# A two-layer hybrid backbone on one core: the gated projection of one mixer group produced channel-major, and the router of the mix stage reading the un-normed sum

**Profile.** How to read it: one execution, slowest core, us unless ns; L and a number is a source line. 1 busy time by engine, 2 the same in 40 slices (tenths; PEclk the granted TensorE clock), 3 DMA queues, 4 the chain that set the end, 5 groups by cost and what they waited for, 6 DMA issues and landing times.

```text
span 2843.3 us, 41184 instructions
## 1 busy us (share of the span) xinstructions
PE 2575.4 (91%) x15516; PEld 1743.6 (61%) x15516; DVE 1277.2 (45%) x2737; ACT 578.8 (20%) x1202; POOL 785.1 (28%) x844
## 2 busy tenths in 40 slices
PE   5999989999899499999969998999999965999994
PEld 2555566665565287787635556566655534887783
DVE  2555545556775612211125554555577744212222
ACT  1333222212111111111123332221122110111111
POOL 0000024444542023333300000434464411333332
PEclk8999999999899599999979999999999976999997
DMA  7433322122543778778643333212153335788774
GB/s 274 167 117 119 107 99 76 58 75 80 201 140 108 284 256 300 276 272 307 194 154 104 115 120 107 88 64 76 64 187 132 141 136 195 273 289 295 274 272 150
DMA packets 225928, 479.55 MB, mean 169 GB/s; under 512 B 27822, under 2 KB 81790, under 8 KB 223358
## 3 DMA queue, kind: packets, MB, share of 16 engines
q1 hardware_dynamic: 205214, 421.07, 41.4%
q0 software_dynamic: 14336, 37.76, 5.4%
q10 hardware_dynamic: 6240, 18.87, 1.8%
HBM read 394.54 MB, written 83.12 MB: 168 GB/s over the span
## 4 chain that ended last, share of the span: by engine, by line
PE 78%; DVE 10%; issue 4%; DMA 3%; ACT 2%; POOL 1%; SPq 1%; POOLq 0%; DVEq 0%; ACTq 0%
PE bank L823 22%; PE bank L854 18%; PE bank L864 8%; PE bank L830 7%; PE bank L907 6%; DVE work L1515 5%; PE bank L794 5%; PE bank L1012 3%; ACT work L1227 2%; PE bank L870 2%; PE bank L922 1%; PE bank L1146 1%; DMA work<-x_d 1%; DVE work L1969 1%; DVE work L1966 1%
## 5 line engine op out<-in xcount | busy, mean ns | idle before, releaser
L823 PE MATMUL bank<-work 128*128 128x512 f32 (+1 forms) x1728 | 737.3, 574 | 23.0 <-ACT work L1227 12.6
L823 PEld LDWEIGHTS bank<-work 128*128 128x128 f32 x1728 | 318.6, 192 | 339.6 <-issue 303.1
L854 PEld LDWEIGHTS bank<-work 128*128 128x128 f32 x4096 | 511.0, 192 | 16.5 <-issue 16.5
L854 PE MATMUL bank<-work 128*128 128x144 f32 x4096 | 512.3, 288 | 2.0 <-DVE work L1515 2.0
L1515 DVE TENSOR_TENSOR work<-work 128x256 f32<-128x256 f32 (+3 forms) x629 | 362.4, 605 | 203.2 <-PE bank L1012 105.2
L1227 ACT ACTIVATE work<-bank 128x256 f32<-128x256 f32 (+3 forms) x620 | 238.6, 424 | 887.7 <-PE bank L854 331.7
L1227 ACT ACTIVATE work<-work 128x256 f32<-128x256 f32 (+3 forms) x247 | 169.1, 685 | 839.8 <-DVE work L1515 515.5
L1515 DVE TENSOR_TENSOR work<-bank,work 128x144 f32<-128x144 f32 (+2 forms) x218 | 90.1, 420 | 522.4 <-ACT work L1227 515.3
L794 PE MATMUL bank<-cst,work 128*128 128x128 f32 (+2 forms) x1376 | 189.1, 286 | 115.5 <-DVE work L1985 37.4
L2238 POOL DMA_INDIRECT x_d<-work x128 | 168.1, 1313 | 438.4 <-DVE work L1752 409.1
L907 PE MATMUL bank<-work 128*128 128x512 f32 x576 | 260.7, 606 | 4.9 <-ACT work L1227 3.0
(11 more groups left out here) (160 smaller groups left out, 2191.5 us busy)
## 6 DMA issues: line engine op xcount, KB each, us to landing
work<-in_w_gate_dram SPq DMA_DIRECT2D x32, 2048.0 KB, 8.4
work<-in_w_up_dram SPq DMA_DIRECT2D x32, 2048.0 KB, 13.4
work<-in_w_down_dram SPq DMA_DIRECT2D x32, 2048.0 KB, 11.2
work<-in_w_ada_dram SPq DMA_DIRECT2D x32, 1024.0 KB, 5.9
work<-sum_d SPq DMA_DIRECT2D x18, 1024.0 KB, 5.1
work<-in_w_ada_dram SPq DMA_DIRECT2D x8, 2048.0 KB, 13.1
work<-in_w_in_dram SPq DMA_DIRECT2D x8, 2048.0 KB, 14.4
hT_d<-work SPq DMA_DIRECT2D x18, 512.0 KB, 3.2
```

The source lines that it names most:

```text
L823: mm = pe.matmul(bank[:, bk, 0:w.shape[-1]], h[:, ch, :], w[:, ch, :], start=(ch == 0), stop=(ch == DC - 1))
L854: mm = pe.matmul(bank[:, 4 + f, o:o + CAP_S + CAP_P], w[:, ch, f * P:(f + 1) * P], e_xt[:, ch, :], start=(ch == 0), stop=(ch == DC - 1))
```

**Starting point.**

| | us |
|---|---|
| three runs | 2842.34, 2847.45, 2849.7; median 2847.45 |
| span of the profiled execution | 2843.3 |
| start of layer 0 | 47.6 |
| projection and recurrence, layer 0 / 1 | 336.0 / 342.5 |
| SSD and retention, layer 0 | 343.0 |
| mix stage, layer 0 | 211.8 |
| routing, layer 0 | 56.5 |
| experts, layer 0 | 438.7 |

**Reference program.**

```python
for l in range(DEPTH):                                   # DEPTH = 2
    h = rms_norm(x, norm1_g) * (1 + sc1) + sh1
    q, i, f_f, f_b, g = split(h @ w_in)[HGRN2 part]      # 5 * 256 columns
    q = silu(q) * 64 ** -0.5
    f = lb + (1 - lb) * sigmoid(f_raw)                   # each direction, lb per channel
    key = (1 - lb) * sigmoid(-f_raw)
    o, s = bidirectional_recurrence((q, key, i, log f) of each direction)
    ...                                                  # SSD and retention groups
    x = x + g1 * (concat(y_hg, y_ssd, y_ret) @ w_out)
    h = rms_norm(x, norm2_g) * (1 + sc2) + sh2
    aff = softmax(h @ w_router)                          # 16 experts
    x = x + g2 * expert_choice_ffn(h, aff, ...)          # top 128 (16) tokens of each expert
```

**Change tried.** In the projection stage the query and the forget gates are produced channel-major: a 128x128 block of the weights is stationary and the tile's 128 tokens move (`query_channels`, `forget_channels`); only the value stays token-major, with 256 moving columns (`value_rows`). The ten transposes per tile and their copies are gone. The lower bounds become one number per partition (`lb_cols`), from four turned rows that travel with the other vectors. The outputs and states of a tile move behind the first level of the next tile, the transposes and the modulation of tile t+2 are done in two halves inside tile t (all but the first two tiles' modulation on ACT), and the block pieces stand in other places between the levels. The decay halvings are made one per level. Buffers of query, value, key, decay and `h_ah` become double. The last tile's `z_h[0]` is loaded one tile earlier. In the start of layer 0 the matmuls wait for the first 272 of the constants' 2958 columns only; the mask and the remaining constants are loaded later, and the 512-wide lower bounds and their way through memory are gone.

In the mix stage the router works on the un-normed sum: `router_weights` multiplies the router's weights by the modulation scale once per layer and for each of the two kinds of tile, and the shift becomes a bias row. Per tile, 8 transposes take `r_x1`, DVE and ACT copy one half each, `router` runs with 32 stationary columns in four column strips and 128 moving columns, in the middle of `project(n, 1)`; ACT copies the strips out, one small matmul (`pick`) adds them and turns them, and DVE scales by the second norm and adds the bias. SP arrives at barrier 4 before the last stores have landed; POOL waits for them ahead of its first gather.

```diff
-                for ch in range(DC):
-                    mm = turn(bank[:, ch // 4, (ch % 4) * P:(ch % 4 + 1) * P], p_xn[:, ch * P:(ch + 1) * P])
-                mm.then_inc(sem["p_xT"], 1)
+            def query_channels(h, b):
+
+                for ch in range(DC):
+                    mm = pe.matmul(bank[:, 0, b * P:(b + 1) * P], p_w["A"][:, ch, b * P:(b + 1) * P], h[:, ch, :], start=(ch == 0), stop=(ch == DC - 1))
+                return mm
...
+            def forget_channels(h, b):
+
+                w0 = (b + 2) % 4 * P
+                for ch in range(DC):
+                    mm = pe.matmul(bank[:, 1, b * P:(b + 1) * P], p_w["B"][:, ch, w0:w0 + P], h[:, ch, :], start=(ch == 0), stop=(ch == DC - 1))
+                return mm
...
-                    mm = pe.matmul(bank[:, 1, 0:NE], r_ht[:, ch, :], w_r[:, ch, :], start=(ch == 0), stop=(ch == DC - 1))
+                    g = ch % 4
+                    mm = pe.matmul(bank[32 * g:32 * g + 32, 3, 0:P], r_wr[:, cd, ch, :], r_ht[:, ch, :], start=(ch < 4), stop=(ch >= 4))
                 mm.then_inc(sem["r_lg"], 1)
+
+            def pick(n):
+
+                pe.wait_ge(sem["r_hta"], by("r_hta", n))
+                pe.wait_ge(sem["r_lgc"], before("r_lgc", n))
+                pe.matmul(bank[:, 1, 0:NE], r_l4, cst[:, C_PICK:C_PICK + NE], start=True, stop=True).then_inc(sem["r_lg"], 1)
...
-            def forget(t, n):
+                dve.scalar_tensor_tensor(out=h_q[t % 2], in0=bank[:, 0, 0:256], scalar=HD ** -0.5, in1=h_sq, op0=ALU.mult, op1=ALU.mult)\
+                    .then_inc(sem["p_q"], 1)
+
+            def forget(l, t, n):
                 dve.wait_ge(sem["p_eB"], by("p_eB", n))
-                f, k = h_in[t % 2][:, H_F:H_F + 512], h_in[t % 2][:, H_K:H_K + 512]
-                tt(f, f, h_lb[:, 1, :]).then_inc(sem["p_f"], 1)
-                tt(k, k, h_lb[:, 1, :]).then_inc(sem["p_f"], 1)
+                K, f = h_K[t % 2], h_f[t % 2][:, 0:2, :]
+                K4, f4 = (v.rearrange("p a (b t) -> p (a b) t", b=2) for v in (K, f))
+                tt(K4, K4, bc(lb_cols[:, l, 1, 0:4], P)).then_inc(sem["p_f"], 1)
...
+            def router_weights(nl):
+                ln = Link(dve, "a_diag", nl)
+                ln.i = 4
+                ln(dve.memset(r_wr, 0.0))
+                for cd in range(2):
+                    tt(r_wb[:, cd], w_r[:, :, :], bc(shift2[:, cd, :], NE))
+                    last = tt(r_wr[:, cd, :, 0:NE], w_r[:, :, :], bc(scale2[:, cd, :], NE))
+                ln(last)
...
-                dve.tensor_copy(lg_all[:, t, :], bank[:, 1, 0:NE]).then_inc(sem["r_lgc"], 1)
+                dve.scalar_tensor_tensor(out=lg_all[:, t, :], in0=bank[:, 1, 0:NE], scalar=small[:, 2:3], in1=r_bias[:, int(t > 0), :],
+                                         op0=ALU.mult, op1=ALU.add).then_inc(sem["r_lgc"], 1)
...
+                arrive(sp)
                 for name, k in (("r_xst", l * NT + NT), ("r_nst", l * NT + NT), ("s_out", nl)):
                     sp.wait_ge(sem[name], by(name, k))
                     sp.sem_inc(tick, 1)
-                barrier(sp, l, 4)
+                meet(sp, l, 4)
```

More of the change, by code:

```diff
@@ L110, in shape_constants @@
             c[:, C_SIN + tile * 64 + j * 32:][:, :32] = si * sc
-    for j in range(2):
+    for j in range(NE):
         c[:, C_PICK + j] = i % 32 == j
@@ L1060, in _, with outputs @@
+                def outputs(t, n):
                     pe.wait_ge(sem["h_lc"], by("h_lc", n))
@@ new lines, in _ @@
+                for i in range(1, 5):
+                    grams(t, n, i)
+                    mm = channels_of(z_h[0], i, i + 1)
+                channels_of(z_h[0], 5, 6).then_inc(sem["u_mm"], 1)
+                grams(t, n, 5)
+                pe.wait_ge(sem["z_in"], by("z_in", l * NT + 2))
+                pe.wait_ge(sem["h_oe"], before("h_oe", n))
+                channels_of(z_h[1], 4, 5, 2)
+                grams(t, n, 6)
+                channels_of(z_h[1], 5, 6, 2).then_inc(sem["u_two"], 1)
@@ L1070, in _ @@
+                grams(t, n, 7)
+                pe.wait_ge(sem["u_ev"], by("u_ev", l * NT + 1))
+                channels_of(z_h[1], 0, 2)
+                keys_back(t, n)
+                channels_of(z_h[1], 2, 4).then_inc(sem["u_mm"], 1)
+                outputs(t, n)
+                pe.wait_ge(sem["u_ev2"], by("u_ev2", nl))
+                states(t, n)
                 barrier(pe, l, 2)
```

714 lines of the change are left out of this document (381 added, 333 removed).

**Forecast.** TensorE, busy 91% of the span, was taken to set the pace in middle tiles, transfers at layer 0's start. Terms -31.8 + 1.4 - 13 - 23 - 5 = -71.4 took the span from 2843.3 to 2771.9, median 2776 us; range 2752 to 2812.

**Outcome.** The kernel now needs 3.7% less time.

The changed kernel takes 2740.95 us (median of 4 runs, 2739.36 to 2743.37) against 2847.88 for the kernel before (4 runs beside it); the ratio is 0.9628, 95% interval 0.9614 to 0.9641.

The account below looks back on a forecast made before the run.

Parts of the forecast that it names:

- Middle tiles: Sixteen projection-stage tiles in both layers: 31.6 us each, 505.6 in all, a change of -31.8 us.
- half a dip per tile at 0.8: Middle tiles: half a low-clock dip of 0.8 us kept per tile, raising 31.2 us to 31.6.
- The sum of a tile: Middle tile: 32.57 us at full clock, with work and waits removed and costs added, becomes 31.2 us before the clock allowance.
- Does DVE keep up?: Middle tiles, levels: DVE keeps pace with TensorE, with 0.5 us of slack at the shortest piece.
- That rival: Middle tiles: TensorE waits for the levels, the -31.8 us is lost, 2808 us; chance 0.15.
- no dips at all and all waits gone: Rival, middle tiles: no low clock, 16 x 0.4 + 5 us more gained, 2764 us; chance 0.15.
- that slower case: Rival, middle tiles: weight loads show in 128-column rows at 0.160 us each, 83 us more, 2859; chance 0.03.
- Before the first tile and last tile: Projection stage, both layers: +1.4 us before the first tile; -6.5 us per last tile, -13 in two layers.
- Mix stage: Router and stage end: -4 us over eight tiles, -6 at the end, -11.5 per layer, -23 in two.
- Start: Start of layer 0: 2303 KB fewer ahead of the last slab, 6.9 us, less small DVE steps: -5 us.
- The nine small DVE steps: Start of layer 0: nine dependent DVE steps come in at the end, adding about 1.5 to 2 us.
- All else: Rest of the kernel outside the named stretches: predicted change 0.

**Why the prediction was wrong.**

The side was right, and so were the prices of the work that goes. The step that failed is the sum of the middle tiles: its clock term rests on a mechanism that the runs refute, and its other terms are mis-sized. The forecast missed by 35 us: 19.2 in the middle tiles, 9.6 in the mix stage, 2.5 in the start, 2.3 in the last tiles, 0.2 before the first, less 3.5 elsewhere. The last 4.8 are no work of the kernel: I set the median 4.15 us above the profiled span, as in the kernel before, and here the profiled execution is the slowest of the four and the median lies 0.65 below its span.

- **Middle tiles, -51 for -31.8.** Three errors, worked out from the rows. The clock: "half a dip per tile at 0.8" was 0, 16 x 0.4 = 6.4 us. I reasoned that outputs and states still stand next to the first level, so that a row of small matmuls is left. The runs show that in the changed kernel such a row keeps the clock as long as no idle time stands in it (none of fourteen periods low at 5.2 us; five with 0.50 us of waiting, none with that filled), and the change takes the waits away too. That the waits of 0.27 to 0.60 us were the cause in the kernel before is inferred: no run fills them there. The sum of a tile: 31.2 against 30.72, 7.7 us. In it block G's two pieces take 1.94 us each where they took 2.03, the four transposes of the keys 0.53 for 0.65, the second modulation rows 1.00 for 1.07, and the 18 transposes less 8 are 1.17 rather than 1.1. Nothing of this was in a term of mine. The bookkeeping: I took sixteen full tiles, but the first of each layer has no columns, outputs and states (2.5 us) and the eighth no transposes (0.8); less the waits of 1.08 and 0.54 us that the two first tiles have, this is 5 us. The 128-column rows and the switches went as costed: query and value take 7.5 us for block A's 7.0, the forget gates 7.8 for 7.65, the levels 0.2 more.
- **Does DVE keep up?** Yes: no idle time ahead of a level from the second tile on. That rival had 0.15, and nothing of it shows. The rival "no dips at all and all waits gone" (0.15) is what happened in the middle tiles, and its 2764 was high for the other reasons named here.
- **Weight loads.** In the middle of the tiles 16 rows of 128 columns take 1.88 us ahead of other full matmuls (0.118 each) and 1.98 ahead of a level, where 16 x 0.112 + 0.2 = 1.99 was counted; that slower case did not come.
- **Before the first tile and last tile, +1.2 and -15.3 for +1.4 and -13.** The costs were right: the wait for `hT_d` put back is worth 4.6 us in layer 0 with the slow matmuls behind it, 4.9 in layer 1, where 3.5 + 1.3 stood in the sum. The last tile of layer 1 gave 8.3 us, that of layer 0 7.0, where 6.5 was taken from layer 0's rows; before, the one of layer 1 had the lower granted clock (0.92 and 0.96).
- **Mix stage, -16.0 and -16.6 for -11.5.** The miss is the term of each tile: 1.1 us from router to router in the full tiles, 0.8 in the last three, where I took 0.5, having worked out 0.6 and rounded it down. The strips take 0.57 us (taken: 0.65), `pick` 0.14 (0.25), splitting the projection 0.1 (0.2), and a wait of 0.25 goes that I did not see in the rows. Seven intervals lost 6.8 us. The second tile's wait (-1.9 with its share, predicted -2) and the end (-7.3, where 7 was worked out and 6 taken) were as costed.
- **Start, -7.5 for -5.** The transfers gave 4.7 by the run that puts them back (taken: 6.9). The nine small DVE steps, for which I added 1.5 to 2, cost nothing in this profile: they end at 34.8 us, and the columns they precede are ready 1.0 us later. In six of the ten profiles with this start they do stand in the way, with a wait of 5.05 us ahead of the first transposes in place of 4.34, so 0.7 us. The rest is open, as said.
- **All else, +3.5 for 0.** The SSD stage of layer 1 is 2.1 us longer at an unchanged program, that of layer 0 is not.
- **The range** leaned on a margin to the slow side (2812). On the fast side it had 24 us, less than the middle tiles' 19.2 and the mix stage's 9.6 together: most terms erred toward less gain, and they added up. The measured time lies 11 us below the range.

**What to carry to other kernels.**

When a change takes away waits as well as work, count the clock with it: here the idle time in a row of small matmuls cost twice, and five throwaway transposes in its place kept the clock that 0.5 us of waiting lost. Sum a loop's first and last turn by themselves, and do not round every term to the safe side. A piece of work moved to cover one wait leaves another: before moving it, find what it covered where it stood (1.64 us here).

**What the runs showed of the hardware.**

- Idle time of 0.50 us within a row of small matmuls went with a granted clock of 0.95 in five of fourteen periods, and in seven with 18 more transposes in the row (+1.5 to 1.6 us each); with the idle time filled there were none, and none with the 18 transposes in a row of 5.2 us without idle time.
- Behind an idle time of 3.1 to 3.6 us matmuls run at the low clock at first: 16 rows of 128 columns took 3.18 us in place of 2.05, at a granted clock of 0.60.
- 16 rows of 128 columns take 1.98 us between two levels with the switch, 0.124 each, and 1.88 behind transposes, 0.118 each: 1.2 and 1.1 times their columns at the pace of 512-column rows (0.107). The Trainium skill (TensorE: Matmul & The Clock Gate, Back-to-back issue gap) gives a spacing of 81 ns at 128 columns, by an estimate from that page 1.5 times the columns. The measurement disagrees in this shape.
- In column strips 16 rows of 32 by 128 take 0.57 us, 0.036 each, at full clock, and 1.1 us at the low one.
